# Taking the last two weight pairs of each layer's last output chunk together, token tile by token tile

## The chip, the cores and the metric

The kernel runs on one NeuronCore of a Trainium2 chip. Five engines work side by side, each through its own queue of instructions: TensorE (PE, matmuls), VectorE (DVE), ScalarE (ACT), GpSimd (POOL, here only a few fills) and SyncE (SP, which issues most of the loads). They wait for each other on semaphores: an instruction may wait until a counter has reached a value, and may raise a counter when it is done. The metric is the device time of one execution in microseconds; lower is better.

## The reference

Two layers work on 256 latent tokens and 256 context tokens of width 2048. Layer 0 mixes tokens by bidirectional gated linear attention with 4 heads, layer 1 by differential softmax attention with 8 heads. Each layer normalizes, modulates, projects, mixes, gates and projects back:

```
for i in range(DEPTH):
    h  = rmsnorm(x, norm_w[i]) * (1.0 + scale[:, None]) + shift[:, None]
    hc = rmsnorm(ctx, norm_w[i]) * (1.0 + scale_c) + shift_c
    if i % N_MIXERS == 0:
        y, yc = gla_mixer(h, hc, ...)        # ends in  (o * silu(g)) @ w_out
    else:
        y, yc = diff_mixer(h, hc, ...)       # ends in  (o * silu(g)) @ w_out
    x = x + gate[:, None] * y
    if not last:
        ctx = ctx + gate_c * yc
return x
```

The change concerns the last part of both layers: the product with `w_out` and the gated sum with the residual.

## The kernel before

**Tiles.** The 512 tokens are 4 token tiles of 128 (`NT`): two of the latent stream, two of the context. The width is 16 k-tiles of 128 (`NK`). A product is made in chunks of 512 output columns (`CW`); a chunk goes through its 16 k-tiles in 8 weight pairs (`PAIRS`), two k-tiles each. Each token tile of a chunk is summed in a PSUM bank of its own, `bank[0]` to `bank[3]`.

**Three matmuls for one.** Activations and weights are split into a high part and a rest (`acts_hi`, `acts_lo`, `w_hi`, `w_lo`). For each k-tile and token tile three matmuls are added up: high by rest, high by high, rest by high. So a pair has 24 matmuls in layer 0 (2 k-tiles, 4 token tiles) and 12 in layer 1's output, where the two latent tiles alone are wanted.

**The ring.** Weights pass through `RING` = 4 slots; pair p uses slot p % 4. SP loads a pair into `w_raw`. ACT copies it to `w_hi` (`split`, L507), which waits for the load and for `pair_done`, since PE must be done with the pair that used the slot four pairs earlier. DVE subtracts to get `w_lo` (`low`, L1313), which waits for ACT's split and raises `w_split`. PE waits for `w_split` before a pair (L896) and raises `pair_done` with the pair's last matmul (L915). SP waits for `w_split` of the old pair before it loads a slot anew (`load_pair`, L375).

**Chunks.** They are numbered through: 12 for layer 0's heads, then four for its output (`OUT0` to `OUT0 + 3`), sixteen for layer 1's heads (from `DIFF`), and four for its output (from `OUT1`, handled by `output_pair`, L1271). The pairs of chunk `DIFF` thus follow those of `OUT0 + 3` in the ring: `DIFF`'s pair 2 takes the slot of pair 6, its pair 3 the slot of pair 7.

**The end of layer 0.** In `project` (L917) PE takes the pairs of `OUT0 + 3` in order, and after a pair what the call hangs there (`after`, `background`). After pair 5 these are eight matmuls of a modulation product (L868), after pair 6 two matmuls that spread the residual gates over the rows (`block_gates`, L892) and a column sum (`column_sum`, L876), which needs a copy made by ACT (`segment_rows`, L559). Behind pair 7 come transposes of the new residual (L1162) and one matmul that spreads the inverse norms (L1184), then `DIFF`.

The matmul that completes token tile 0, 1 or 2 raises `acc_ok` (L913). DVE works in the order written in `after_layer0` (L1621): the weight rests of pairs 4 to 7, those of `DIFF`'s pairs 0 to 2 (L1625), two copies of the gates (`gate_copy`, L1608), a small step on the modulation columns (`take_columns`, L1369), and then for each token tile a multiply of the bank by the gate (L1636) and an add to the residual (L1638). ACT's order is `split` of `DIFF`'s pairs 0 and 1, `segment_rows`, `split` of pairs 2 and 3, and the squares of the four tiles for the next norm (`slice_squares`, L715), which wait for the adds. From the squares come the inverse norms, the diagonal (L1652) and L1184.

**The end of layer 1.** `output_pair` takes the 32 pairs of the output in order; the last two are pairs 6 and 7 of column group 3. DVE's `result` (L1896) multiplies each of the two tiles by the gate (L1905) and adds the residual (L1907); the first tile waits for `acc_ok`, the second for `pair_done`. When both are done ACT issues the two stores (L812).

Of the kernel before, what the change touches and what calls it, by code (L numbers as in the profile page):

```python
# [15 lines left out]
P = 128  # L16
D = 2048
NT = 4
TOK = NT * P
X0, X1, C0, C1 = range(NT)  # L20
NK = D // P
CW = 512
PAIRS = NK // 2
RING = 4
# [12 lines left out]
OUT0 = 3 * G_HEADS  # L37
DIFF = OUT0 + 4
OUT1 = DIFF + 2 * A_HEADS
# [85 lines left out]
def build(nc, io, out):  # L125
    with ExitStack() as ctx:
        def sb(name, shape, dt=F32):
            return ctx.enter_context(nc.sbuf_tensor(name, shape, dt))

        def sem(name):  # L130
            return ctx.enter_context(nc.semaphore(name))


        hi = sb("acts_hi", [P, NK, TOK], F32R)
        lo = sb("acts_lo", [P, NK, TOK], F32R)
        w_hi = sb("w_hi", [P, RING, 2, CW], F32R)
        w_lo = sb("w_lo", [P, RING, 2, CW], F32R)
# [91 lines left out]
        bank = [ctx.enter_context(nc.psum_tensor(f"bank{i}", [P, CW], F32)) for i in range(8)]  # L229
# [27 lines left out]
        w_split = sem("w_split")  # L257
        pair_done = sem("pair_done")
        acc_ok = sem("acc_ok")
# [567 lines left out]
        def _(pe):  # L827
# [52 lines left out]
            def background(c, p):  # L880

                for m in range(BACKGROUND):
                    if quad_after(m) == c * PAIRS + p and not (c < OUT0 and c % 3 == 1 and p == 0):
                        background_quad(m)
                if (c, p) == (OUT0 + 3, 6):
                    column_sum(5)
# [8 lines left out]
            def project_pair(c, p, tiles, rows_stationary, frees=None, acts=None, halves=range(2)):  # L895
                pe.wait_ge(w_split, c * PAIRS + (p + 1 + RING))  # L896
                for j in halves:
                    if acts is not None:
                        pe.wait_ge(acts_ok, acts + 2 * p + j + 1)
                    k, wh, wl = 2 * p + j, w_hi[:, p % RING, j], w_lo[:, p % RING, j]  # L900
                    for t in range(tiles):
                        if k == 0 and frees is not None:
                            pe.wait_ge(freed[t], frees(t))
                        x = slice(t * P, (t + 1) * P)
                        if rows_stationary:
                            ops = ((hi[:, k, x], wl), (hi[:, k, x], wh), (lo[:, k, x], wh))
                        else:
                            ops = ((wl[:, x], hi[:, k, :]), (wh[:, x], hi[:, k, :]), (wh[:, x], lo[:, k, :]))
                        for i, (a, b) in enumerate(ops):
                            last = pe.matmul(bank[t][:], a, b, start=(k == 0 and i == 0),  # L910
                                             stop=(k == NK - 1 and i == 2))
                        if k == NK - 1 and t < tiles - 1:
                            last.then_inc(acc_ok, 1)  # L913
                    if j == 1:
                        last.then_inc(pair_done, 1)  # L915

            def project(c, frees, rows_stationary, tiles=NT, acts=None, after=None):  # L917

                for p in range(PAIRS):
                    project_pair(c, p, tiles, rows_stationary, frees, acts)
                    if after is not None:
                        after(p)
                    background(c, p)
# [181 lines left out]
            def gla_head(h):  # L1107
                c = h * 3
                if h > 0:
                    pe.wait_ge(d2_ok, h)  # L1110
                    project(c, lambda t: c, False, after=lambda p: head_transposes(h - 1, {4: range(3), 5: range(3, 4)}[p]) if p in (4, 5) else None)
                gate_logits(h)
                project(c + 1, lambda t: c + 1, True,
                        after=lambda p: unit_scores(h, 0) if p == 5 else None)

                def after(p):
                    if p in (0, 3, 6):
                        unit_scores(h, {0: 1, 3: 2, 6: 3}[p])
                    elif p == 5 and h == G_HEADS - 1:
                        pe.wait_ge(d2_ok, G_HEADS)  # L1120
                        column_sum(4)

                project(c + 2, lambda t: c + 2, True, after=after)
                head_outputs(h)
# [62 lines left out]
            def frees(h, second):  # L1187

                def of(t):
                    return h * 2 + (DIFF + second) if t < 2 else h + DIFF  # L1190
                return of
# [79 lines left out]
            def output_pair(s):  # L1271

                j, kp = out1_pair(s)
                c, p = OUT1 + s // PAIRS, s % PAIRS
                pe.wait_ge(w_split, c * PAIRS + (p + 1 + RING))
                for e in range(2):
                    k, wh, wl = 2 * kp + e, w_hi[:, p % RING, e], w_lo[:, p % RING, e]
                    if j < 2:
                        pe.wait_ge(acts_ok, 3 * NK + k + 1 if j == 0 else 4 * NK if kp == 7 else 3 * NK + 14)
                    for t in range(2):  # L1280
                        b = 2 * (j % 2) + t
                        if k == 0:
                            pe.wait_ge(freed[b], (OUT1 if b < 2 else DIFF + A_HEADS) + j // 2)
                        x = slice(t * P, (t + 1) * P)
                        for i, (a, w) in enumerate(((hi[:, k, x], wl), (hi[:, k, x], wh), (lo[:, k, x], wh))):
                            last = pe.matmul(bank[b][:], a, w, start=(k == 0 and i == 0), stop=(k == NK - 1 and i == 2))  # L1286
                        if k == NK - 1 and t == 0:
                            last.then_inc(acc_ok, 1)
                last.then_inc(pair_done, 1)

            behind_last = {1: key_transposes, 3: query_transposes_last, 4: attention_scores, 9: weight_transposes,
                           10: attention_outputs, 13: output_transposes}
            for s in range(4 * PAIRS):
                output_pair(s)
                if s in behind_last:
                    behind_last[s](A_HEADS - 1)


        @block.vector
# [665 lines left out]
```

## Time and profile before

| what | value |
|---|---|
| time, median of 3 runs | 1706.65 us (1706.2 to 1708.12) |
| span of the profiled execution | 1704.7 us |
| median time less that span | 1.95 us |
| PE busy | 1649.0 us, 97% of the span, 7872 matmuls |
| DVE busy | 895.4 us, 53% |
| ACT busy | 562.6 us, 33% |
| chain that ended last, by engine | PE 86%, DVE 7%, DMA 4%, ACT 1% |

The span runs from the first to the last instruction of the profiled execution; the time of a run is a little longer. An engine's busy time is the sum of its instructions' durations, and matmuls overlap in the engine, so that their starts stand closer together than their durations say: a 128x512 matmul is shown with 0.39 us, and the next one starts 0.23 us after it. The chain of work is followed back from the last instruction, at each step to what released it. In timelines the number in square brackets is how long the engine had been idle before the instruction, with what ended that. The granted clock of PE is a share of 2.4 GHz; 0.50 is 1.2 GHz.

### The profile page before, as it was taken

How to read it: one execution, taken by the hardware profiler on the slowest of the kernel's cores; microseconds unless marked ns; L12 is line 12 of the kernel's file. 1: busy time of each engine (PE TensorE's matmuls, PEld its weight loads, DVE VectorE, ACT ScalarE, POOL GpSimd, SP SyncE). 2: the span in 40 equal slices, each digit the busy share in tenths (PEclk: the TensorE clock that was granted, in tenths of full speed). 3: DMA queues.
4: the chain of work that ended last, by engine and by line, in shares of the span. 5: the costliest groups of instructions: out<-in, count | busy, mean ns of one | idle time of the engine just before them, and what ended most of it. 6: DMA issues, size and time to landing. Idle time of an engine off the chain costs nothing.

```text
span 1704.7 us, 19327 instructions
## 1 busy us (share of the span) xinstructions
PE 1649.0 (97%) x7872; PEld 1256.2 (74%) x7872; DVE 895.4 (53%) x1527; ACT 562.6 (33%) x834; POOL 2.2 (0%) x9
## 2 busy tenths in 40 slices
PE   4899999999999999999999899999999999999998
PEld 3457877787768777877777677777787788777777
DVE  4337442644264426553233567575665657465864
ACT  3224332333243324532222343232323323232432
POOL 0000000000000000000000000000000000000000
PEclk9799999999999999999999899999999999999999
DMA  9994334532452255235544327244532634342544
GB/s 319 381 382 160 125 130 161 205 108 72 166 184 83 65 184 186 75 123 211 182 138 171 114 89 263 74 136 136 170 119 94 206 103 131 128 136 75 158 154 132
DMA packets 153694, 265.55 MB, mean 156 GB/s; under 512 B 10267, under 2 KB 94165, under 8 KB 144357
## 3 DMA queue, kind: packets, MB, share of 16 engines
q1 hardware_dynamic: 149856, 256.28, 44.3%
q10 hardware_dynamic: 3748, 8.03, 1.3%
q8 instruction: 62, 1.02, 0.2%
q14 instruction: 28, 0.22, 0.0%
HBM read 262.18 MB, written 2.10 MB: 155 GB/s over the span
## 4 chain that ended last, share of the span: by engine, by line
PE 86%; DVE 7%; DMA 4%; ACT 1%; SPq 1%; issue 1%; ACTq 0%; DVEq 0%
PE bank L910 65%; PE bank L1286 4%; PE bank L868 3%; DMA ada_w<-in_ada_w 3%; PE bank L1090 2%; PE bank L1037 2%; DVE w_lo L1313 2%; PE bank L1214 2%; PE bank L1230 2%; PE bank L840 1%; DVE work L1537 1%; DMA u<-in_ctx 1%; ACT w_hi L507 1%; DVE work L1636 1%; PE bank L892 1%
## 5 line engine op out<-in xcount | busy, mean ns | idle before, releaser
L1313 DVE TENSOR_TENSOR w_lo<-w_raw,w_hi 128x1024 fp32r<-128x1024 f32 x288 | 350.6, 1223 | 529.6 <-ACT w_hi L507 529.0
L910 PE MATMUL bank<-w_lo,acts_hi 128*128 128x512 f32 x1536 | 616.0, 401 | 8.3 <-DVE work L1787 3.1
L910 PE MATMUL bank<-w_hi,acts_lo 128*128 128x512 f32 x1536 | 599.5, 390 | 0.0
L910 PE MATMUL bank<-w_hi,acts_hi 128*128 128x512 f32 x1536 | 599.3, 390 | 0.0
L507 ACT ACTIVATE w_hi<-w_raw 128x1024 fp32r<-128x1024 f32 x288 | 303.4, 1059 | 812.2 <-PE bank L910 741.0
L910 PEld LDWEIGHTS bank<-w_lo,acts_hi 128*128 128x128 f32 x1536 | 288.8, 188 | 101.8 <-issue 32.8
L910 PEld LDWEIGHTS bank<-w_hi,acts_lo 128*128 128x128 f32 x1536 | 288.7, 188 | 62.0
L910 PEld LDWEIGHTS bank<-w_hi,acts_hi 128*128 128x128 f32 x1536 | 289.2, 188 | 60.1 <-issue 3.4
L910 PE MATMUL bank<-acts_hi,w_lo 128*128 128x512 f32 x256 | 104.2, 407 | 4.3 <-DVE acts_lo L1407 4.3
L910 PE MATMUL bank<-acts_lo,w_hi 128*128 128x512 f32 x256 | 101.0, 395 | 0.0
L910 PE MATMUL bank<-acts_hi,w_hi 128*128 128x512 f32 x256 | 101.0, 394 | 0.0
L910 PEld LDWEIGHTS bank<-acts_hi,w_lo 128*128 128x128 f32 x256 | 49.0, 191 | 26.6 <-issue 16.9
L868 PE MATMUL bank<-ada_w,silu_p 128*32 128x512 f32 x512 | 63.0, 600 | 2.1 <-DMA ada_w<-in_ada_w 2.1
L910 PEld LDWEIGHTS bank<-acts_hi,w_hi 128*128 128x128 f32 x256 | 48.9, 191 | 10.4 <-issue 0.7
L910 PEld LDWEIGHTS bank<-acts_lo,w_hi 128*128 128x128 f32 x256 | 48.8, 190 | 10.6
L1286 PE MATMUL bank<-w_lo,acts_hi 128*128 128x512 f32 x128 | 51.2, 400 | 3.8 <-DVE acts_lo L1762 3.1
L1286 PE MATMUL bank<-w_hi,acts_lo 128*128 128x512 f32 x128 | 49.9, 390 | 0.0
L1286 PE MATMUL bank<-w_hi,acts_hi 128*128 128x512 f32 x128 | 49.8, 389 | 0.0
L1090 PE MATMUL bank<-work 128*128 128x512 f32 x96 | 41.8, 592 | 0.0
L1037 PEld LDWEIGHTS bank<-work 128*64 128x64 f32 (+1 forms) x512 | 37.8, 150 | 4.9
L1037 PE MATMUL bank<-work 128*64 128x64 f32 (+2 forms) x512 | 40.7, 256 | 0.0
L868 PEld LDWEIGHTS bank<-ada_w,silu_p 128*32 128x32 f32 x512 | 12.5, 108 | 33.2 <-issue 27.2
(189 smaller groups left out, 1276.1 us busy)
## 6 DMA issues: line engine op xcount, KB each, us to landing
ada_w<-in_ada_w SPq DMA_DIRECT2D x64, 1024.0 KB, 7.7
w_raw<-in_diff_w_in SPq DMA_DIRECT2D x256, 256.0 KB, 3.0
w_raw<-in_gla_w_in SPq DMA_DIRECT2D x64, 512.0 KB, 3.7
w_raw<-in_gla_w_in SPq DMA_DIRECT2D x64, 256.0 KB, 3.0
u<-in_ada_w SPq DMA_DIRECT2D x32, 512.0 KB, 9.6
w_raw<-in_gla_w_out SPq DMA_DIRECT2D x32, 512.0 KB, 4.1
w_raw<-in_diff_w_out SPq DMA_DIRECT2D x32, 512.0 KB, 4.3
ada_w<-in_ada_w SPq DMA_DIRECT2D x28, 512.0 KB, 9.8
```

What stands on the lines that cost most here:

```text
L507: act.activation(w_hi[:, p % RING], raw[:, p % RING], ACT.Copy).then_inc(w_hi_ok, 1)
L840: last = pe.matmul(bank[6 + q % 2][32 * j:32 * j + 32, :], silu_p[:, 2 * i + j // 2, :], quad_slot[slot][:, j, :], start=(i == 0), stop=(i ...
L868: last = pe.matmul(bank[7][32 * j:32 * j + 32, :], silu_p[:, m % NK, :], quad_slot[m % 2][:, j, :], start=first, stop=last_of, skip_group_ ...
L892: pe.matmul(b[:], sel[:, at_:at_ + 1].broadcast_to([P, P]), gate_sums[:], start=True, stop=True)\
L910: last = pe.matmul(bank[t][:], a, b, start=(k == 0 and i == 0), stop=(k == NK - 1 and i == 2))
L1037: return pe.matmul(out_, k_part, q_part, start=start, stop=True, skip_group_check=True)
L1090: last = pe.matmul(bank[4 + t % 3][:], at[:, b, col:col + P], v_sb[:, kt, :], start=(i == 0), stop=(i == len(READ[t]) - 1))
L1214: pe.matmul(bank[4 + i][:], qT[:, m, t * P:(t + 1) * P], kT[:, m, :], start=True, stop=True)\
L1230: last = pe.matmul(bank[6][:, t * A_DV:(t + 1) * A_DV], aT[:, kt, t * P:(t + 1) * P], kv[:, kt, A_DV:CW], start=(kt == 0), stop=(kt == NT ...
L1286: last = pe.matmul(bank[b][:], a, w, start=(k == 0 and i == 0), stop=(k == NK - 1 and i == 2))
L1313: dve.tensor_tensor(w_lo[:, p % RING], raw[:, p % RING], w_hi[:, p % RING].bitcast(F32), ALU.subtract)\
L1537: last = dve.tensor_tensor_scan(dst, ones[:], src, 0.0, ALU.mult, ALU.add)
```

## The change

PE no longer takes pairs 6 and 7 one after the other. It waits for the weight rests of both, and then goes through the token tiles; for each tile it takes the four k-tiles of both pairs. What `project` hung between the two pairs in `OUT0 + 3` now stands ahead of both. `pair_done` is still raised by each pair's own last matmul, `acc_ok` by the last matmul of every tile but the last. The same is done for the last two pairs of layer 1's output. The instructions of the other engines are the same, in the same order.

```diff
+            def project_last(c):
+
+                for p in (6, 7):
+                    pe.wait_ge(w_split, c * PAIRS + (p + 1 + RING))
+                for t in range(NT):
+                    x = slice(t * P, (t + 1) * P)
+                    for p in (6, 7):
+                        for j in range(2):
+                            k, wh, wl = 2 * p + j, w_hi[:, p % RING, j], w_lo[:, p % RING, j]
+                            for i, (a, b) in enumerate(((hi[:, k, x], wl), (hi[:, k, x], wh), (lo[:, k, x], wh))):
+                                last = pe.matmul(bank[t][:], a, b, start=False, stop=(k == NK - 1 and i == 2))
+                        if t == NT - 1:
+                            last.then_inc(pair_done, 1)
+                    if t < NT - 1:
+                        last.then_inc(acc_ok, 1)
+
             def project(c, frees, rows_stationary, tiles=NT, acts=None, after=None):
                 for p in range(PAIRS):
+                    if c == OUT0 + 3 and p == 6:
+                        after(p)
+                        background(c, p)
+                        project_last(c)
+                        break
                     project_pair(c, p, tiles, rows_stationary, frees, acts)
@@
-            for s in range(4 * PAIRS):
+            for s in range(4 * PAIRS - 2):
                 output_pair(s)
                 if s in behind_last:
                     behind_last[s](A_HEADS - 1)
+            for p in (6, 7):
+                pe.wait_ge(w_split, (OUT1 + 3) * PAIRS + (p + 1 + RING))
+            for t in range(2):
+                x = slice(t * P, (t + 1) * P)
+                for p in (6, 7):
+                    for e in range(2):
+                        k, wh, wl = 2 * p + e, w_hi[:, p % RING, e], w_lo[:, p % RING, e]
+                        for i, (a, w) in enumerate(((hi[:, k, x], wl), (hi[:, k, x], wh), (lo[:, k, x], wh))):
+                            last = pe.matmul(bank[2 + t][:], a, w, start=False, stop=(k == NK - 1 and i == 2))
+                    if t == 1:
+                        last.then_inc(pair_done, 1)
+                if t == 0:
+                    last.then_inc(acc_ok, 1)
```

PE at the end of layer 0, before: the eight modulation matmuls, pair 6, the gate broadcasts and the column sum, pair 7 (k-tiles 14 and 15).

```order
L868 MATMUL bank7<-ada_w,silu_p 32x512 x3
L910 MATMUL bank0<-w_lo,acts_hi 128x512 [waits w_split]
...
L910 MATMUL bank3<-w_hi,acts_lo 128x512
L892 MATMUL bank5<-gate_sums,sel_sb 128x512 [waits gate_ok,seg_ok,x1T_ok]
L892 MATMUL bank6<-gate_sums,sel_sb 128x512
L876 MATMUL bank7<-sel_sb,ada_rows 128x8 [waits seg_ok]
L876 MATMUL bank7<-sel_sb,ada_rows 128x8 x3
L910 MATMUL bank0<-w_lo,acts_hi 128x512 [waits w_split]
...
L910 MATMUL bank3<-w_hi,acts_lo 128x512
L1162 MATMUL bank4<-ident_sb,u 128x128 [waits gate_ok,x1T_ok,x1_ok]
```

The same place on PE after the change; L927 is the matmul of `project_last`, and between the rows shown a bank has its 12 matmuls in a row.

```order
L868 MATMUL bank7<-ada_w,silu_p 32x512 x3
L892 MATMUL bank5<-gate_sums,sel_sb 128x512 [waits gate_ok,seg_ok,x1T_ok]
L892 MATMUL bank6<-gate_sums,sel_sb 128x512
L876 MATMUL bank7<-sel_sb,ada_rows 128x8 [waits seg_ok]
L876 MATMUL bank7<-sel_sb,ada_rows 128x8 x3
L927 MATMUL bank0<-w_lo,acts_hi 128x512 [waits w_split]
...
L927 MATMUL bank1<-w_lo,acts_hi 128x512
...
L927 MATMUL bank2<-w_lo,acts_hi 128x512
...
L927 MATMUL bank3<-w_lo,acts_hi 128x512
L927 MATMUL bank3<-w_hi,acts_hi 128x512
L927 MATMUL bank3<-w_hi,acts_lo 128x512
...
L1183 MATMUL bank4<-ident_sb,u 128x128 [waits gate_ok,x1T_ok,x1_ok]
```

The gate broadcasts and the column sum moved ahead of both pairs, and the banks are finished one after the other; bank 3 holds the last matmul of pair 6 (the 42nd of the 48) and that of pair 7 (the 48th).

DVE at the same place, in both kernels (line numbers of before): the weight rests, of which the eight are pairs 3 to 7 of `OUT0 + 3` and 0 to 2 of `DIFF`, the gate copies, the column step, and the four tiles.

```order
L1313 TENSOR_TENSOR w_lo<-w_raw,w_hi 128x1024 [waits w_hi_ok] x8
L1608 COPY work<-bank5 128x512 [waits gate_t]
L1608 COPY work<-bank6 128x512 [waits gate_t]
L1369 TENSOR_TENSOR mod<-bank7,cols2 128x32 [waits mod_sum]
L1636 TENSOR_TENSOR work<-bank0,work 128x512 [waits acc_ok,xres_in,gate_ok]
L1638 TENSOR_TENSOR u<-work,u 128x512 [waits freed0]
L1636 TENSOR_TENSOR work<-bank1,work 128x512 [waits acc_ok]
...
L1636 TENSOR_TENSOR work<-bank3,work 128x512 [waits pair_done]
L1638 TENSOR_TENSOR u<-work,u 128x512 [waits freed3]
```

Nothing moved on DVE; only the matmuls that raise the counters it waits for did.

## Rows read from the trace of the kernel before

**Rows 1.** The page's first part: span, and PE's busy time.

```profile
span 1704.7 us, 19327 instructions
PE 1649.0 (97%) x7872; PEld 1256.2 (74%) x7872; DVE 895.4 (53%) x1527; ACT 562.6 (33%) x834; POOL 2.2 (0%) x9
```

**Rows 2.** The chain of work at the layers' border: start us, us, what.

```profile
948.35 5.71 PE bank L910 x24
954.06 1.72 PE bank L892 x4
...
960.25 0.70 DVE work L1636
...
964.96 0.70 DVE u L1638
...
965.68 0.73 ACT work L715 x2
...
968.94 2.07 PE bank L1184 x2
...
973.88 7.69 PE bank L910 x24
...
982.01 16.37 PE bank L910 x72
```

**Rows 3.** Timeline of PE in pair 7: matmuls 18 and 24 of the pair's 24.

```profile
960.40 0.39 PE L910 MATMUL bank<-w_hi,acts_lo 128*128 128x512 f32 x1
...
961.76 0.39 PE L910 MATMUL bank<-w_hi,acts_lo 128*128 128x512 f32 x1
```

**Rows 4.** Timeline of ACT at the border; L507 here splits DIFF's pairs 2, 3, 6.

```profile
948.42 0.60 ACT L559 ACTIVATE ada_rows<-bank 128x512 f32<-128x512 f32 x1 [0.76 <-PE bank L868]
954.15 1.06 ACT L507 ACTIVATE w_hi<-w_raw 128x1024 fp32r<-128x1024 f32 x1 [5.14 <-PE bank L910]
962.25 1.06 ACT L507 ACTIVATE w_hi<-w_raw 128x1024 fp32r<-128x1024 f32 x1 [7.04 <-PE bank L910]
963.21 0.61 ACT L715 ACTIVATE work<-u 128x512 f32<-128x512 f32 x1
...
993.02 1.06 ACT L507 ACTIVATE w_hi<-w_raw 128x1024 fp32r<-128x1024 f32 x1 [1.39 <-PE bank L910]
```

**Rows 5.** Timeline of DVE: rests of pair 7 and of DIFF's pair 2, then copies.

```profile
934.97 1.23 DVE L1313 TENSOR_TENSOR w_lo<-w_raw,w_hi 128x1024 fp32r<-128x1024 f32 x1 [6.34 <-ACT w_hi L507]
...
955.25 1.23 DVE L1313 TENSOR_TENSOR w_lo<-w_raw,w_hi 128x1024 fp32r<-128x1024 f32 x1 [6.33 <-ACT w_hi L507]
956.39 1.28 DVE L1608 COPY work<-bank 128x512 f32<-128x512 f32 x2
957.59 0.18 DVE L1369 TENSOR_TENSOR mod<-bank,cols 128x32 f32<-128x32 f32 x1
```

**Rows 6.** DIFF's start: windows (last numbers: granted clock, DMA share, GB/s); PE's timeline.

```profile
974.00:978.00 4.00, 4.00 (x10) 3.13 (x11) 4.00 (x11) 3.19 (x8) 0.00 (x0) 0.50 0.02 4
978.00:982.00 4.00, 4.00 (x21) 3.34 (x20) 2.08 (x6) 0.66 (x2) 0.00 (x0) 0.99 0.00 0
...
974.45 0.63 PE L910 MATMUL bank<-w_hi,acts_hi 128*128 128x512 f32 x1
974.88 0.63 PE L910 MATMUL bank<-w_hi,acts_lo 128*128 128x512 f32 x1
```

**Rows 7.** Timeline of the program's end: last weight rest, last matmuls, last multiplies.

```profile
1688.99 1.23 DVE L1313 TENSOR_TENSOR w_lo<-w_raw,w_hi 128x1024 fp32r<-128x1024 f32 x1 [1.50 <-ACT w_hi L507]
...
1697.61 0.39 PE L1286 MATMUL bank<-w_hi,acts_lo 128*128 128x512 f32 x1
...
1698.11 0.69 DVE L1905 TENSOR_TENSOR work<-bank,ada_w 128x512 f32<-128x512 f32 x1 [7.89 <-PE bank L1286]
1698.29 0.39 PE L1286 MATMUL bank<-w_hi,acts_lo 128*128 128x512 f32 x1
...
1699.44 0.69 DVE L1905 TENSOR_TENSOR work<-bank,ada_w 128x512 f32<-128x512 f32 x1
```

## The prediction

> **What bounds the kernel now.** I read the first part of the page first: TensorE (PE) is busy for 97% of a span of 1704.7 us [rows 1], so all its matmuls must run anyway and only the places where PE waits can give time back. The edit touches two of them. The first is the border between the layers, which the chain of work that ended last shows in order of time [rows 2]: pair 6 of the last output chunk (24 matmuls, 5.71 us with what leads in), the two gate broadcasts of L892 (1.72), pair 7, and then no matmul but VectorE (DVE) from 960.25, where it takes up the first finished token tile. Four times a multiply (L1636) and an add (L1638) run back to back until 965.66; then ScalarE (ACT) squares the last tile, a short run of small steps makes the diagonal, one matmul (L1184) spreads it, and the first matmul of the next chunk (named DIFF in the code) starts at 973.88. Every one of these is released by the one before, so what delays the four multiply-add pairs delays layer 1 whole. The second place is the end of the program, read from the timeline: the last matmul starts at 1698.29, DVE multiplies tile 0 from 1698.11 and tile 1 from 1699.44 [rows 7].
>
> **The order of work.** Per token tile the two pairs hold 4 k-tiles by 3 matmuls, 12 matmuls. Before, in layer 0, tile 0 was complete with matmul 39 of the 48, the others with 42, 45 and 48. Now they are complete with 12, 24, 36 and 48, and the gate work of L892 and L876 stands ahead of all 48 instead of between the pairs. No matmul is added or removed. At the full clock 72 matmuls took 16.37 us, 0.227 each [rows 2]; the last matmul therefore starts where it did, near 961.76 [rows 3]. One entry into the chunk's matmuls goes and one into L892 comes; such an entry took 5.71 - 24 x 0.227 = 0.26 us [rows 2], so the seams are between -0.26 and +0.26, and I take 0.
>
> **Does PE wait where it is now asked earlier?** Both pairs' weight rests (w_lo, L1313) must be there before the first of the 48. Pair 7's was begun at 934.97 and takes 1.23, done at 936.2, some 12 us before the pairs start [rows 5]; cost 0. The column sum of L876 now comes one pair earlier and needs the ACT copy of L559, begun at 948.42 and 0.60 long [rows 4], done by 949.02; the two L892 matmuls (1.72 from about 948.4) run until about 950.1 and hide it; without that cover it would cost about 0.7. At the program's end the last L1313 starts at 1688.99 and ends by 1690.2 [rows 7], while the last 24 matmuls start at 1698.29 - 23 x 0.227 = 1693.1; cost 0.
>
> **The signal that moves the wrong way.** Pair 6's count on pair_done is raised by its own last matmul. That was matmul 24 of 48 with the gate work behind it; it is now matmul 42, because pair 6's share of tile 3 is done almost last. On pair_done for pair 6 waits the ACT split of DIFF's pair 2 (it overwrites the same slot of w_hi). On that split waits DVE's L1313 for the same pair, and this L1313 stands on DVE ahead of the two gate copies (L1608), the column step (L1369) and all four multiply-add pairs. Before, split and rest were begun at 954.15 and 955.25 [rows 4, 5], well ahead of 960.25, and cost nothing. After:
> - matmul 42 starts at 960.40 [rows 3];
> - the split follows a last matmul's start by 0.49 (961.76 to 962.25) [rows 3, 4], so at 960.89;
> - L1313 follows the split's start by 1.10 (954.15 to 955.25) [rows 4, 5], so at 961.99;
> - from L1313's start to L1369's 2.34 (955.25 to 957.59) and 0.2 for L1369 and the hand-over [rows 5], so L1636 on tile 0 starts at 964.53 instead of 960.25 [rows 2].
>
> That is **+4.28 us**. All four tiles are long complete or complete in time (the last at about 962.3), so the four pairs run back to back in the same 5.4 us as before and end at 969.94 instead of 965.66. Behind this point nothing is hidden: ACT's squares, which before ran from 963.21 [rows 4] and ended on the last add at 965.68 [rows 2], now follow the adds one by one and again end on the last.
>
> The Trainium skill says of this in "TensorE: Matmul & The Clock Gate", in the section on the array's architecture, that ScalarE and VectorE take their queues strictly in order, while TensorE may draw weight loads forward. That speaks against the edit: were DVE able to pass the waiting L1313, the sum would be that of the third case below. No row of the trace shows DVE passing a wait.
>
> **Queued elsewhere.** SyncE's bias loads for layer 1 wait on L892's broadcasts, which start near 948.4 instead of 954.06 [rows 2], and so go out earlier, and with them the loads for DIFF's pairs 4 and 5 behind them. The load of DIFF's pair 6 waits on the delayed L1313, at most 961.99 - 955.25 = 6.7 us later. Its split is at 993.02, where ACT was kept waiting by PE and not by a DMA [rows 4]; some 30 us cover it, and the cost is 0. POOL has nothing there.
>
> **The clock.** PE idles longer at the border: from 961.76 [rows 3] to the last add it was 3.9 us [rows 2] up to the transposes, and will be 8.2. The granted clock was already 0.50 (1.2 GHz) at 974 to 978 and 0.99 at 978 to 982 [rows 6], so the drop itself is paid before too: the first 24 matmuls of DIFF took 7.69 us [rows 2] against 24 x 0.227 = 5.46, 2.2 us for it. A matmul at the low clock takes 0.43 (974.45 to 974.88) [rows 6]; the window from 974 to 978 holds 10 [rows 6]. Had the clock come back at once, the border would be 2.2 shorter; had all 24 run slow, 24 x 0.43 = 10.3, it would be 2.6 longer. The work from the first transpose on is the same as before, only later, so I take 0, near the row itself, and keep -2.2 and +2.6 as ends.
>
> **The end of the program.** Tile 0 is complete with matmul 12 of the last 24 instead of 21, so its multiply and add are over (about 1697.4) before tile 1 is complete. Tile 1's multiply then starts 0.50 behind the last matmul's start, as tile 0's did (1697.61 to 1698.11), at 1698.79 instead of 1699.44 [rows 7]: **-0.65 us**. The store waits for both tiles as before.
>
> **The sum.** +4.28 - 0.65 = +3.63 us on the span: 1708.3 for the profiled execution. The median of the three runs, 1706.65, lies 1.95 above that execution's span; I leave that part unchanged and predict 1710.3.
>
> **The rivals.**
> First, the clock comes back later: behind the longer pause all 24 matmuls of DIFF's first pair run at 0.43. For it speaks that PE does nothing for twice as long; against it that the transposes and L1184, right ahead of the pair, stand to it as before. 1710.3 + 2.6 = 1712.9.
>
> Second, the edit does what its order promises and costs nothing at the border, or a later wait swallows the shift. DVE would take the tiles up as they complete, and only the end's 0.65 would stay: 1706.0, not slower. More could not be won at the border, because ACT's squares start only behind the split of DIFF's pair 3 (962.25) at 963.21, and at 0.82 each ((965.68 - 963.21) / 3) the fourth starts at 965.68 as it did [rows 2, 4]. The point from which it decides: tile 0's multiply may not start later than 960.25, so L1313 not later than 957.7, the split not later than 956.6, and pair 6's last matmul not later than 956.1, which is matmul 23 of the 48. It is matmul 42. For a swallowed shift I find no row: the loads follow L1313 and the splits, and move along. "Loop structure matters more than you think" on the same page of the Trainium skill calls it good form to copy one output tile out of PSUM while the next tile's matmuls run; by that rule this case is the outcome, and the rows agree with it at the program's end alone.
>
> Third, the early tiles let PE take its transposes up so soon that the clock never drops: L1184 then takes 0.86 (half of L892's 1.72) instead of 2.07, and DIFF's first pair saves 2.2, so 1706.0 - 1.2 - 2.2 = 1702.6. It needs the second rival's condition, and the small steps behind the squares would still leave PE idle.
>
> **How the numbers follow.** My forecast has 0.78, the late clock 0.09, the free border 0.10, the kept clock 0.03. A measurement of this kernel can tell about 0.2% from no change, which is 3.4 us, 1710.06; the forecast lies only 0.2 above it. The clock's return moves it both ways and the three runs stand at -0.45 and +1.47 around their median, so of the 0.78 I put 0.48 above the bound and 0.30 within it. Slower: 0.48 + 0.09 = 0.57; within: 0.30 + 0.10 = 0.40; faster: 0.03. The range: downwards half of the clock's 2.2 and 0.45 of the runs, 1708.8; upwards half of 2.6 and 1.47, 1713.1. It leaves out the free border and the kept clock, 0.13, and little of the rest.
>
> **What the changed profile would show.** Right: ACT's split for DIFF's pair 2 starts some 1.4 us ahead of the one for pair 3, not 8; the first L1636 of the last chunk starts 4.3 us later, directly behind L1369, no longer ended by PE; the squares wait for DVE; PE's pause up to the transposes is near 8 us; at the end the second L1905 waits for PE. Wrong: if DVE starts L1636 while the 48 matmuls run, the signal's step is wrong; if PE waits in front of the 48, the step on early waits; if the border moves as said and the span does not, the step that nothing swallows it.

## The result and the profile after

The changed kernel takes 1710.21 us (median of 20 runs, 1708.09 to 1713.0), the kernel before 1706.61 us (20 runs, 1704.84 to 1711.61). The ratio is 1.0016 with a 95% interval of [1.001, 1.0023]: slower by 0.16%. That is clear of no change; on the bound of 0.2% that the prediction drew, the interval lies on both sides. The medians lie 3.60 us apart; the ratio gives 2.7 us (1.7 to 3.9).

The first part of the page of the changed kernel, as [rows 1] of before:

```profile
span 1708.6 us, 19329 instructions
PE 1648.4 (96%) x7872; PEld 1256.8 (74%) x7872; DVE 895.5 (52%) x1527; ACT 561.8 (33%) x834; POOL 2.2 (0%) x9
```

The same 7872 matmuls take nearly the same busy time, and the span has grown by 3.9 us: the time went into waiting. Line numbers after the inserted function have moved: L1313 is now L1347, L1608 is L1642, L1369 is L1403, L1636 and L1638 are L1670 and L1672, L1162 is L1183, L1184 is L1205, L1905 is L1939; L927 is the new order's matmul at the border, L1326 that at the program's end.

The chain of work at the layers' border (start us, us, what), which answers to [rows 2]:

```profile
951.97 9.66 PE bank L927 x42
...
961.72 1.07 ACT w_hi L507
...
963.95 1.28 DVE work L1642 x2
965.24 0.10 DVE mod L1403
965.33 0.64 DVE work L1670
...
970.71 0.73 ACT work L715 x2
...
973.95 1.87 PE bank L1205 x2
975.82 2.87 issue
978.69 7.33 PE bank L910 x24
```

Before, the chain went from the 15th matmul of pair 7, which completes tile 0, straight to DVE's first multiply at 960.25:

```profile
956.57 3.56 PE bank L910 x15
```

Now it runs through 42 matmuls of the 48, then ScalarE's split, DVE's weight rest, the gate copies, and only then reaches the multiplies. The timeline has the pieces; in square brackets stands how long the engine had been idle and what ended that ([rows 3 to 5] of before):

```profile
949.20 1.98 PE L892 MATMUL bank<-gate_sums,sel_sb 128*128 128x512 f32 x4
...
951.83 0.48 PE L927 MATMUL bank<-w_lo,acts_hi 128*128 128x512 f32 x1
...
961.23 0.39 PE L927 MATMUL bank<-w_hi,acts_lo 128*128 128x512 f32 x1
...
961.72 1.06 ACT L507 ACTIVATE w_hi<-w_raw 128x1024 fp32r<-128x1024 f32 x1 [11.79 <-PE bank L927]
...
962.59 0.39 PE L927 MATMUL bank<-w_hi,acts_lo 128*128 128x512 f32 x1
...
962.81 1.23 DVE L1347 TENSOR_TENSOR w_lo<-w_raw,w_hi 128x1024 fp32r<-128x1024 f32 x1 [12.98 <-ACT w_hi L507]
963.08 1.06 ACT L507 ACTIVATE w_hi<-w_raw 128x1024 fp32r<-128x1024 f32 x1 [0.30 <-PE bank L927]
...
965.27 0.69 DVE L1670 TENSOR_TENSOR work<-bank,work 128x512 f32<-128x512 f32 x1
...
966.73 0.63 ACT L715 ACTIVATE work<-u 128x512 f32<-128x512 f32 x1 [2.59 <-DVE u L1672]
```

DVE stands idle for 12.98 us before L1347 while PE finishes tile after tile; the multiplies of tiles 0 to 2 behind it could have been taken up meanwhile. Matmul 42 starts at 961.23, the last at 962.59. The first multiply starts 2.68 us behind the last matmul's start, where before it started 1.51 us ahead of it (960.25 against 961.76, [rows 2, 3]).

The end of the program, timeline, answering to [rows 7]:

```profile
1700.69 0.69 DVE L1939 TENSOR_TENSOR work<-bank,ada_w 128x512 f32<-128x512 f32 x1 [5.85 <-PE bank L1326]
...
1702.92 0.39 PE L1326 MATMUL bank<-w_hi,acts_lo 128*128 128x512 f32 x1
...
1703.34 0.69 DVE L1939 TENSOR_TENSOR work<-bank,ada_w 128x512 f32<-128x512 f32 x1 [1.23 <-PE bank L1326]
```

Here the order does what it should: DVE has finished tile 0 and waits 1.23 us for tile 1, whose multiply starts 0.42 us behind the last matmul's start instead of 1.15.

Between the two profiled executions the 3.9 us divide so: the last matmul of layer 0 starts 0.83 later. That is not the edit's: PE was 0.92 later before the two pairs began (the transposes behind pair 3 start at 934.54 instead of 933.62), and e2_end_only, which is the kernel before up to there, has them at 935.02. Further, from that matmul to DIFF's first (the border, below) it is 16.10 us instead of 12.12, +3.98; DIFF's first pair takes 7.33 instead of 7.69, -0.36; the stretch from there to the program's last matmul is 0.18 longer (4.63 - 0.83 - 3.98 + 0.36); behind that matmul -0.73.

### The profile page after: what moved, and what is told of

The parts are those of the page before. It is cut to its first block, busy times and chain, and to the rows that moved or that the text cites. A ratio compares the mean times of both kernels' runs of the same rounds, so it can differ in the third digit from the quotient of the medians.

```text
span 1708.6 us, 19329 instructions
## 1 busy us (share of the span) xinstructions
PE 1648.4 (96%) x7872; PEld 1256.8 (74%) x7872; DVE 895.5 (52%) x1527; ACT 561.8 (33%) x834; POOL 2.2 (0%) x9
## 4 chain that ended last, share of the span: by engine, by line
PE 86%; DVE 7%; DMA 4%; ACT 1%; SPq 1%; issue 1%; ACTq 0%; DVEq 0%
PE bank L910 65%; PE bank L1307 4%; PE bank L868 3%; DMA ada_w<-in_ada_w 3%; PE bank L1111 2%; PE bank L1058 2%; DVE w_lo L1347 2%; PE bank L1235 2%; PE bank L1251 2%; PE bank L840 1%; DVE work L1571 1%; DMA u<-in_ctx 1%; ACT w_hi L507 1%; DMA u<-in_ada_w 1%; DVE work L1670 1%
## 5 line engine op out<-in xcount | busy, mean ns | idle before, releaser
L1347 DVE TENSOR_TENSOR w_lo<-w_raw,w_hi 128x1024 fp32r<-128x1024 f32 x288 | 350.4, 1223 | 535.1 <-ACT w_hi L507 534.7
L910 PE MATMUL bank<-w_lo,acts_hi 128*128 128x512 f32 x1520 | 609.2, 401 | 8.7 <-DVE work L1821 3.1
L910 PE MATMUL bank<-w_hi,acts_hi 128*128 128x512 f32 x1520 | 593.1, 390 | 0.0
L910 PE MATMUL bank<-w_hi,acts_lo 128*128 128x512 f32 x1520 | 593.0, 390 | 0.0
L507 ACT ACTIVATE w_hi<-w_raw 128x1024 fp32r<-128x1024 f32 x288 | 303.0, 1057 | 813.5 <-PE bank L910 730.5
L1307 PE MATMUL bank<-w_lo,acts_hi 128*128 128x512 f32 x120 | 48.1, 401 | 3.8 <-DVE acts_lo L1796 3.1
L1307 PE MATMUL bank<-w_hi,acts_lo 128*128 128x512 f32 x120 | 46.8, 390 | 0.0
L1307 PE MATMUL bank<-w_hi,acts_hi 128*128 128x512 f32 x120 | 46.7, 389 | 0.0
```

Of the source, the lines that this page charges most:

```text
L507: act.activation(w_hi[:, p % RING], raw[:, p % RING], ACT.Copy).then_inc(w_hi_ok, 1)
L1347: dve.tensor_tensor(w_lo[:, p % RING], raw[:, p % RING], w_hi[:, p % RING].bitcast(F32), ALU.subtract)\
```

## The experiments

The theory is that pair 6's count on `pair_done` comes with matmul 42 instead of 24, and on it hang, one behind the other, ScalarE's split, DVE's weight rest and everything queued behind that rest. There are three rivals: the new order of matmuls or the early gate work costs the time; PE's longer pause does, by the clock; or the squares' place on ScalarE decides.

The measured values in one table. "Border" is the time from the start of layer 0's last matmul to the start of DIFF's first; L1184 is the matmul that spreads the inverse norms (its line differs by kernel); "tail" is from the start of the program's last matmul to the end of the span.

| kernel | median us | ratio to before, 95% interval | border | of it L1184 | tail |
|---|---|---|---|---|---|
| before | 1706.61 | | 12.12 | 2.07 | 6.4 |
| changed | 1710.21 | 1.0016 [1.001, 1.0023] | 16.10 | 1.87 | 5.7 |
| e1_border_only | 1710.99 | 1.0026 [1.0016, 1.0037] | 16.26 | 2.04 | 6.4 |
| e2_end_only | 1706.40 | 0.9998 [0.999, 1.0007] | 11.17 | 1.12 | 5.7 |
| e3_late_count | 1710.41 | 1.0018 [1.0009, 1.0027] | 15.51 | 1.51 | 6.4 |
| e4_rest_later | 1706.19 | 0.9997 [0.9988, 1.0006] | 12.06 | 2.08 | 5.7 |
| e5_pair7_split_later | 1703.63 | 0.9981 [0.9972, 0.9989] | 9.11 | 1.12 | 5.7 |
| e6_rest_and_splits_later | 1703.29 | 0.9981 [0.9972, 0.999] | 9.12 | 1.12 | 5.7 |
| e7_split_later_only | 1707.53 | 1.0002 [0.9994, 1.0011] | 12.11 | 2.08 | 6.4 |
| e8_pair7_only | 1705.83 | 0.9996 [0.9987, 1.0004] | 12.06 | 2.08 | 5.7 |

The kernel before that was timed beside them had a median of 1707.11 us (e1 to e4) and 1707.01 us (e5 to e8).

**The signal alone.** In the kernel before, nothing but the place of pair 6's count is changed: it is raised by matmul 41 of the 48 (matmul 42 already raises `acc_ok`).

```diff
+                            if (c, k, t, i) == (OUT0 + 3, NK - 1, 1, 1):
+                                last.then_inc(pair_done, 1)
...
-                    if j == 1:
+                    if j == 1 and (c, p) != (OUT0 + 3, 6):
                         last.then_inc(pair_done, 1)
```

> The kernel before, with its old order of matmuls, gate work and pairs; only pair 6's count on pair_done is raised by matmul 41 of the 48 instead of matmul 24. Theory (the signal alone makes the loss): the split of DIFF's pair 2 starts some 1.6 us before the one of pair 3, the first multiply of the last tiles starts about 4.0 us later than in before and directly behind the column step, and the time grows by 3.9 to 4.1 us. Rival (the new order of matmuls, or the gate work drawn ahead, costs the time): within 0.5 us of before.

Timeline of that kernel at the border (the split's line is L507, the rest L1315, the multiply L1638):

```profile
960.94 1.06 ACT L507 ACTIVATE w_hi<-w_raw 128x1024 fp32r<-128x1024 f32 x1 [11.64 <-PE bank L910]
...
962.03 1.23 DVE L1315 TENSOR_TENSOR w_lo<-w_raw,w_hi 128x1024 fp32r<-128x1024 f32 x1 [12.84 <-ACT w_hi L507]
962.04 0.39 PE L910 MATMUL bank<-w_hi,acts_lo 128*128 128x512 f32 x1
962.53 1.06 ACT L507 ACTIVATE w_hi<-w_raw 128x1024 fp32r<-128x1024 f32 x1 [0.53 <-PE bank L910]
...
964.49 0.69 DVE L1638 TENSOR_TENSOR work<-bank,work 128x512 f32<-128x512 f32 x1
```

The old order of matmuls with the late count shows the changed kernel's picture: the two splits 1.6 us apart, DVE idle for 12.84 us, the first multiply 2.45 us behind the last matmul's start, a shift of 3.96 us. The border is 3.4 us longer rather than 4, since L1184 took 1.51 here and not 2.07. The time is +3.3 us by the medians, [0.09%, 0.27%] by the ratio; the rival's 0.5 us (0.03%) lies outside. The loss needs no new order of matmuls.

**The waiting rest moved away.** The changed kernel, with DVE's rest of DIFF's pair 2 behind the diagonal, and that of pair 3 behind the fourth k-tile:

```diff
-                lows(c + 1, range(0, 3))
+                lows(c + 1, range(0, 3 if j < 3 else 2))
...
-            low(DIFF, 3)
+            low(DIFF, 2)
...
-                if k in (5, 7, 9, 11):
+                if k in (3, 5, 7, 9, 11):
```

> The changed kernel; on VectorE the weight rest of DIFF's pair 2 moves behind the diagonal of the next norm and that of pair 3 behind the fourth k-tile of DIFF's activations, so that no rest that waits for pair 6 stands ahead of the multiplies. Theory: VectorE takes up tile 0 while the 48 matmuls run, and the last add ends some 1.9 us behind the start of the last matmul instead of 8.1; ScalarE's four squares still start only behind its split of DIFF's pair 3, about 1.45 us after the start of the last matmul, and take 0.82 each, so that the border is as long as in before (12.1 us, at most 0.3 shorter). Time: before less the end's 0.7 us. Rival (the longer pause of TensorE, or the early gate work, is what costs): it stays 3 to 4 us above before.

Its timeline (L1670 multiplies tiles 0 and 3, L1672 is the last add, L715 squares tiles 0 and 3):

```profile
954.14 0.69 DVE L1670 TENSOR_TENSOR work<-bank,work 128x512 f32<-128x512 f32 x1 [2.76 <-PE bank L927]
...
961.78 0.39 PE L927 MATMUL bank<-w_hi,acts_lo 128*128 128x512 f32 x1
...
962.20 0.69 DVE L1670 TENSOR_TENSOR work<-bank,work 128x512 f32<-128x512 f32 x1 [1.30 <-PE bank L927]
962.26 1.06 ACT L507 ACTIVATE w_hi<-w_raw 128x1024 fp32r<-128x1024 f32 x1 [0.30 <-PE bank L927]
962.93 0.69 DVE L1672 TENSOR_TENSOR u<-work,u 128x512 f32<-128x512 f32 x1
963.23 0.61 ACT L715 ACTIVATE work<-u 128x512 f32<-128x512 f32 x1
...
965.65 0.63 ACT L715 ACTIVATE work<-u 128x512 f32<-128x512 f32 x1
```

DVE now takes up each tile as PE ends it, and the last add is over at 963.62, 1.84 us behind the last matmul's start. Yet the border is 12.06 us, as before: the squares start at 963.23, behind the split, and the fourth starts at 965.65. The early gate work and the order of matmuls are both in this kernel and cost nothing: the border is that of before, and from the transposes behind pair 3 to the last matmul of layer 0 it is 28.06 us instead of 28.14. PE's pause is broken up here too (the transposes start 1.90 us behind the last matmul's start), so e4 by itself does not part the late signal from the pause. The rows do: the border of the changed kernel grew by 3.98 us, to which the late multiply alone adds 4.19, while behind the pause the transposes took the same 2.82, L1205 0.20 less and DIFF's first pair 0.36 less than in before. The interval of the ratio includes 1, no change; that the time is 0.7 below, as expected, the runs can't tell (medians -0.92, ratio 0.9997), only the tail in the trace does (5.7 against 6.4).

**The end of layer 1, and the border by itself.** Each half of the edit was run without the other. e2_end_only is the kernel before with the edit below, the last two pairs of the program's end by tiles as in the change; e1_border_only is the changed kernel with this part taken back.

```diff
-            for s in range(4 * PAIRS):
+            for s in range(4 * PAIRS - 2):
...
+            for t in range(2):
...
```

> The kernel before with the new order at the end of layer 1 alone. Theory: -0.65 us against before, all of it behind the last matmul: the second multiply of the last chunk starts 0.4 to 0.5 us behind the start of the last matmul, not 1.15. The border stays at 12.1 us from the last matmul of layer 0 to DIFF's first. Rival: the two stores land together in either case and hide it, 0.

> The changed kernel with the end of layer 1 put back as before: only the border between the layers has the new order. Theory (pair 6's count comes late and holds VectorE): the border costs what it cost in the changed kernel, +4.2 us against before, and the end's gain of 0.65 to 0.73 us is missing, so it is slower than the changed kernel by that. From the last matmul of the chunk to DIFF's first matmul about 16.1 us, against 12.1 in before; the last matmul of the program to the span's end about 6.4 us. Rival (the border costs nothing by itself, the new code as a whole shifts something else): no more than 1 us against before.

Timeline of e2_end_only at the program's end:

```profile
1698.95 0.39 PE L1305 MATMUL bank<-w_hi,acts_lo 128*128 128x512 f32 x1
...
1699.37 0.69 DVE L1918 TENSOR_TENSOR work<-bank,ada_w 128x512 f32<-128x512 f32 x1 [1.23 <-PE bank L1305]
```

The second multiply starts 0.42 us behind the last matmul's start, and the tail is 5.7 us, 0.7 shorter than in before. In the time this is too little to be seen: medians -0.71, ratio 0.9998 [0.999, 1.0007]. Its border was expected at 12.1 us and took 11.17, though nothing was changed there; the last section takes this up. The border alone (e1_border_only) costs [0.16%, 0.37%], 3.9 us by the medians; its border is 16.26 us and its tail that of before. That it is slower than the whole changed kernel by the missing 0.7 agrees with the medians (0.78), but these were not timed side by side.

**Where the gain of early tiles is held.** Three kernels, built on before, separate the tiles' order from ScalarE's queue. In the first pair 7 alone goes tile by tile, so that pair 6's count keeps its place; in the second only ScalarE's split of DIFF's pair 3 moves behind the squares; the third has both. The first and third have the new order at the end too. Pair 7 by tiles, in e8 and e5 (`project_last` runs over the four tiles, and in each over the pair's two k-tiles with their three matmuls):

```diff
-                    project_pair(c, p, tiles, rows_stationary, frees, acts)
+                    if (c, p) == (OUT0 + 3, 7):
+                        project_last(c)
+                    else:
+                        project_pair(c, p, tiles, rows_stationary, frees, acts)
```

The split later, in e7 and e5:

```diff
-            splits(DIFF, range(2, 4))
+            splits(DIFF, range(2, 3))
             slice_squares(3)
             rsqrt(G_HEADS + 2, NT)
+            splits(DIFF, range(3, 4))
```

> The kernel before with pair 7 alone taken token tile by token tile at the border and the new order at the end of layer 1; no other engine changed. Theory: VectorE ends its last add 2.0 us earlier, but ScalarE's squares start behind the split of DIFF's pair 3 as before and end where they did, so that the border gains at most 0.3 us and the time is 0.7 us below before. Rival (the squares are not held by that split): 2.7 us below before.

> The kernel before; on ScalarE alone the split of DIFF's pair 3 is moved behind the squares and the inverse norms. No matmul moves. Theory: the last square waits for the last add, which ends where it did, so nothing is gained or lost: within 0.3 us of before. Rival (the split ahead of the squares is what makes the border long): 1 us or more below before.

> The kernel before with pair 7 alone taken token tile by token tile at the border (pair 6 and the gate work stay in front of it, and pair 6's count comes with its old matmul), the new order at the end of layer 1, and on ScalarE the split of DIFF's pair 3 moved behind the squares and the inverse norms. Theory: tiles are complete with matmuls 30, 36, 42 and 48, VectorE keeps up, the last add ends 1.9 us behind the start of the last matmul instead of 3.9, the squares follow, and the border is 10.1 us instead of 12.1: with the end, 2.7 us below before. Rival (the clock decides the border's length): the pause is shorter, the clock stays up and it is 4 us or more below before, or it comes back later and nothing is gained.

Timeline of e8_pair7_only (L1666 is the last add):

```profile
961.68 0.39 PE L926 MATMUL bank<-w_hi,acts_lo 128*128 128x512 f32 x1
...
962.17 1.06 ACT L507 ACTIVATE w_hi<-w_raw 128x1024 fp32r<-128x1024 f32 x1 [7.04 <-PE bank L926]
962.83 0.69 DVE L1666 TENSOR_TENSOR u<-work,u 128x512 f32<-128x512 f32 x1
963.13 0.61 ACT L715 ACTIVATE work<-u 128x512 f32<-128x512 f32 x1
...
965.56 0.63 ACT L715 ACTIVATE work<-u 128x512 f32<-128x512 f32 x1
```

and of e5_pair7_split_later (L715 is the last square, L1200 what L1184 is in before):

```profile
961.13 0.39 PE L927 MATMUL bank<-w_hi,acts_lo 128*128 128x512 f32 x1
...
963.00 0.63 ACT L715 ACTIVATE work<-u 128x512 f32<-128x512 f32 x1 [0.62 <-DVE u L1667]
...
966.25 1.12 PE L1200 MATMUL bank<-work,ones 128*128 128x512 f32 x2 [1.70 <-DVE work L1681]
...
970.24 0.77 PE L911 MATMUL bank<-w_lo,acts_hi 128*128 128x512 f32 x1 [2.87 <-issue]
```

With the tiles early but the split in front, the fourth square starts 3.88 us behind the last matmul's start, as in before (3.92), and the border stays at 12.06. With the split moved and the tiles late, as PE's old order has them, the border stays at 12.11: the fourth square waits for the last add and starts 3.92 us behind the last matmul's start, so there is nothing to gain there either. Its row in e7_split_later_only, where the last matmul starts at 961.59:

```profile
965.51 0.63 ACT L715 ACTIVATE work<-u 128x512 f32<-128x512 f32 x1 [0.60 <-DVE u L1639]
```

With both, the fourth square waits for the last add and starts 1.87 us behind the last matmul's start, and the border falls to 9.11. So with the tiles early, ScalarE's split alone held the whole gain at the border (e8 against e5). Of the 3.0 us, 2.05 is the squares', as expected, and 0.95 is L1184, which took 1.12 us here and not 2.07. It took 1.12 in e2 too, with the border as before, so that part is not shown to be the edit's. By the medians the time is 3.4 us below before, by the ratio 1.9 to 4.8 us.

**The edit, repaired.** The changed kernel with the rests moved as in e4 and the splits of DIFF's pairs 2 and 3 behind the squares:

```diff
-            splits(DIFF, range(2, 4))
             slice_squares(3)
             rsqrt(G_HEADS + 2, NT)
+            splits(DIFF, range(2, 4))
```

> The changed kernel with the rests of DIFF's pairs 2 and 3 moved on VectorE behind the diagonal and the fourth k-tile, and on ScalarE the splits of both pairs moved behind the squares and the inverse norms. Theory: nothing that waits for pair 6 or 7 stands ahead of the tiles on either engine; the last add ends 1.9 us behind the start of the last matmul, the border is 10.1 us against 12.1, and the time is 2.7 us below before. Rival (the squares' place behind the split does not matter): as with the rests alone, 0.7 us below before.

Its chain at the border:

```profile
961.15 0.70 DVE work L1670
...
961.87 0.70 DVE u L1672
...
962.60 0.73 ACT work L715 x2
...
965.85 1.12 PE bank L1205 x2
966.98 2.87 issue
969.84 7.10 PE bank L910 x24
```

1703.29 us, 0.9981 [0.9972, 0.999] of before: with neither queue holding the tiles, the same order of matmuls that lost 0.16% gains 0.19%. Three kernels with this one order thus stand in a row, by their ratios to before: as changed 1.0016, with DVE's queue cleared 0.9997 (e4), with ScalarE's cleared as well 0.9981. This kernel and e5 beat both the kernel before and the changed one, and the runs do not tell the two apart.

## Why the prediction was right

The forecast was 1710.3 us, between 1708.8 and 1713.1; it was 1710.21. The mechanism was right; that the time came out within 0.1 us is luck, since the 20 runs spread over 4.9 us and the medians (3.60 us apart) and the ratio (2.7 us) differ by more than that themselves. Point by point:

- **The signal's step** held, and it is the cause: e3 makes the loss with it alone, and in e4, where what hangs on it is moved away, the loss is gone. Its parts measured 0.49 from matmul 42 to the split, 1.09 to the rest, and 2.46 from the rest to the first multiply (2.54 in the sum). Relative to the last matmul the multiply came 4.19 us later, for 4.28.
- **VectorE's queue in order** held: DVE sat idle for 12.98 us in front of a rest whose input was missing, while tiles 0, 1 and 2 stood complete behind it; in e4, without that rest in front, it took tile 0 up at 954.14, while the 48 were running. The Trainium skill states a strict order for ScalarE's and VectorE's queues in "TensorE: Matmul & The Clock Gate", in the section on the array's architecture; the trace agrees with it by these 12.98 us. One pointer of the prediction was wrong: a DVE that could pass the wait would have made its second rival, the free border, and not its third. e4 shows it, with tiles early and a border of 12.06.
- **The early waits of PE** cost nothing: L892 follows the modulation matmuls within 1.9 us of their start, the first of the 48 follows the column sum 0.8 us after its start, and neither was kept waiting.
- **The end** gave 0.73 us in the trace, for 0.65.
- **Nothing swallows the shift**: right within 0.2 us between DIFF's first pair and the last matmul.
- **The clock**, put at 0, was the term with the largest miss. In the profiled execution L1205 took 0.20 less and DIFF's first pair 0.36 less than before, so that these terms add up to 4.19 - 0.20 - 0.36 - 0.73 = 2.9 us and not 3.63. The ratio's 2.7 us lies nearer to that. But this is one execution of each kernel, and the clock's part differs from one to the next (the last section), so how much of it is the edit's stays open.
- **The chance** came out on the other side: the larger one, 0.57, was on slower by more than 0.2%, and the ratio says 0.16%, with an interval that reaches to both sides of the bound.
- **The free border** as a rival had its reason right and its condition unmet: e4 and e8, where the tiles are early, show no gain at the border, because the squares stand behind a split. The Trainium skill, in "TensorE: Matmul & The Clock Gate", section "Loop structure matters more than you think", calls it good form to copy a result out of PSUM while the next tile's matmuls follow. At this border it paid only once the draining engines' queues were clear (e5, e6); at the program's end it did so at once (a tail of 5.7 us for 6.4).

## What to carry to other kernels

When the order of matmuls is changed so that results are complete earlier, follow every counter that the moved matmuls raise, not only that of the results: finishing tile by tile also finishes the inputs last, and whoever refills their slots may stand ahead of the very work that was to start early. Then read each engine that drains the results by its own queue. Here DVE's queue made the loss, and clearing it alone took the loss away without a gain; the gain was held by ScalarE's queue. Moving ScalarE's split alone, in the old order, gave nothing, and so did early tiles with the split in front: it took both.

## What the runs showed of the hardware

The low clock did not follow from the length of PE's pause alone. In e2_end_only the border is in its old order, and the transposes start 3.95 us behind the last matmul's start, as in before (3.94); but the windows show the clock still at full there (columns as in [rows 6]):

```profile
962.00:966.00 4.00, 1.55 (x7) 0.94 (x5) 3.90 (x7) 2.26 (x5) 0.00 (x0) 1.00 0.94 325
966.00:970.00 4.00, 1.53 (x12) 1.29 (x12) 2.53 (x10) 1.99 (x8) 0.00 (x0) 1.00 0.99 392
970.00:974.00 4.00, 1.12 (x2) 0.30 (x2) 3.73 (x8) 1.59 (x4) 0.00 (x0) 0.77 0.63 212
974.00:978.00 4.00, 3.67 (x9) 2.96 (x10) 4.00 (x11) 3.36 (x8) 0.00 (x0) 0.50 0.09 31
```

The 12 transposes took 1.53 us there and L1184 1.12, against 2.82 and 2.07 in the profiled execution of before, whose row of the transposes is this:

```profile
965.70 2.82 PE L1162 MATMUL bank<-ident_sb,u 128*128 128x128 f32 x12 [3.55 <-DVE u L1638]
```

So one and the same order has a border of 11.2 or 12.1 us. I had read the 12.1 of one execution as the border's length. In every kernel the clock was at 1.2 GHz for part of DIFF's first pair, with matmuls 0.43 us apart there. Behind the long pauses (changed, e1, e3) the time from DIFF's first matmul to the next transposes was 7.1 to 7.2 us, in the other seven kernels 6.9 to 8.4; with one execution of each, whether the pause has a part in that stays open.
